# Expert rows summed by TensorE through diagonal tiles in PSUM, with u and v rows joined in one gather

**Profiler page.** One profiled execution on the slowest core, in us unless ns is written; L12 is line 12 of the kernel. 1 busy time (PEld: TensorE's weight loads), 2 busy tenths in 40 slices (PEclk: granted clock), 3 DMA queues, 4 the chain that ended last, 5 costly groups with the idle time before them and its releaser, 6 DMA issues.

```text
span 1910.6 us, 13844 instructions
## 1 busy us (share of the span) xinstructions
PE 577.6 (30%) x2340; PEld 366.9 (19%) x2340; DVE 1608.2 (84%) x2874; ACT 211.6 (11%) x369; POOL 1248.2 (65%) x1163
## 2 busy tenths in 40 slices
PE   7989300243700431435610143432730000000000
PEld 3547100221700210212610011221530000000000
DVE  3118899979889979997889979997899998988887
ACT  2201100101100110200100110210110000000000
POOL 0004777776746757677756775677766777777775
PEclk9999655566855666657765576756875555555555
DMA  9878998899997999999998999999999788998997
GB/s 353 298 266 311 412 358 297 327 394 377 406 386 282 346 411 412 372 359 413 413 399 296 319 409 412 378 342 413 410 410 334 271 326 316 330 339 308 339 337 269
DMA packets 170279, 675.84 MB, mean 354 GB/s; under 512 B 20720, under 2 KB 20720, under 8 KB 154608
## 3 DMA queue, kind: packets, MB, share of 16 engines
q0 software_dynamic: 147456, 536.94, 74.5%
q1 hardware_dynamic: 22768, 138.30, 18.2%
HBM read 674.12 MB, written 1.05 MB: 353 GB/s over the span
## 4 chain that ended last, share of the span: by engine, by line
issue 40%; DVE 27%; DMA 13%; POOL 9%; PE 8%; DVEq 1%; ACT 1%; POOLq 0%; SPq 0%; ACTq 0%
DMA v_ring<-in_peer_v,staged 10%; DVE junk L1027 6%; DVE h L1043 6%; POOL u_ring L362 5%; PE ps L416 4%; POOL v_ring L362 4%; DMA u_ring<-in_peer_u,staged 2%; PE ps L501 2%; DVE one_hot L992 1%; DVE one_hot L999 1%; DVE key_ab L1002 1%; DVE pair_i L960 1%; DVE pair_i L957 1%; DVE pair_s L959 1%; DVE pair_s L956 1%
## 5 line engine op out<-in xcount | busy, mean ns | idle before, releaser
L362 POOL DMA_INDIRECT u_ring<-in_peer_u,staged x512 | 597.4, 1167 | 299.0 <-issue 135.1
L1043 DVE SCALAR_TENSOR_TENSOR h<-v_ring,coef,h 128x1024 f32<-128x1024 f32 x512 | 661.4, 1292 | 48.8 <-DMA v_ring<-in_peer_v,staged 45.2
L362 POOL DMA_INDIRECT v_ring<-in_peer_v,staged x512 | 577.5, 1128 | 169.7 <-issue 154.2
L1027 DVE SCALAR_TENSOR_TENSOR junk<-xf,u_ring 128x1024 f32<-128x1024 f32 x512 | 628.0, 1227 | 53.9 <-DMA u_ring<-in_peer_u,staged 44.4
L416 PE MATMUL ps<-w_ring,xT 128*128 128x512 f32 (+1 forms) x608 | 273.7, 609 | 216.0 <-ACT sig L643 81.7
L416 PEld LDWEIGHTS ps<-w_ring,xT 128*128 128x128 f32 x608 | 121.2, 203 | 362.3 <-issue 138.9
L351 POOL COPY staged<-ids 128x8 int32 (+1 forms) x128 | 71.9, 562 | 179.3 <-DVE ids L1005 162.4
L710 ACT ACT_TABLE_LOAD x46 | 59.0, 1283 | 751.2 <-DVE junk L1027 751.0
L538 PE MATMUL ps<-xT,w_ring 128*128 128x128 f32 x1024 | 126.5, 289 | 4.5 <-ACT xT L688 4.5
L538 PEld LDWEIGHTS ps<-xT,w_ring 128*128 128x128 f32 x1024 | 125.1, 205 | 6.1 <-ACT xT L688 6.1
L422 PE MATMUL ps<-ident,xf 128*128 128x128 f32 x64 | 14.2, 395 | 307.7 <-DVE xf L853 307.7
(11 more groups left out here) (132 smaller groups left out, 679.2 us busy)
## 6 DMA issues: line engine op xcount, KB each, us to landing
w_ring<-in_w_halves SPq DMA_DIRECT2D x116, 1024.0 KB, 8.4
u_ring<-in_peer_u,staged POOLq DMA_INDIRECT x512, 7.0
v_ring<-in_peer_v,staged POOLq DMA_INDIRECT x512, 6.7
w_ring<-in_w_halves SPq DMA_DIRECT2D x8, 512.0 KB, 10.1
v_ring<-in_w_halves SPq DMA_DIRECT2D x4, 1024.0 KB, 9.0
keysT<-in_keys_t SPq DMA_DIRECT2D x2, 1024.0 KB, 9.4
h<-in_x SPq DMA_DIRECT2D x2, 512.0 KB, 7.1
gain_mix<-in_norm_mix_g SPq DMA_DIRECT2D x2, 512.0 KB, 8.9
```

Of the source, the lines that this page charges most:

```text
L362: pool.indirect_dma_start(out=ring[:, i % RING, :], out_offset=None, in_=table, in_offset=bass.IndirectOffsetOnAxis(ap=staged[:, which, pa ...
L1027: vec.scalar_tensor_tensor(out=junk[:, :], in0=xf[e % BLOCKS][:, :], scalar=1.0, in1=u_ring[:, i % RING, :], op0=ALU.mult, op1=ALU.mult, a ...
L1043: vec.scalar_tensor_tensor(out=hb[:, :], in0=v_ring[:, i % RING, :], scalar=coef[:, bass.ds(vw * UNIT + i, 1)], in1=hb[:, :], op0=ALU.mult ...
```

**Old kernel.**

- median of 3 runs: 1916.72 us (1910.55 to 1917.53)
- profiled execution, its own time: 1912.4 us
- span in the profile: 1910.6 us
- PE / PEld busy: 577.6 us (30%) / 366.9 us (19%)
- VectorE (DVE) busy: 1608.2 us (84%)
- ScalarE (ACT) busy: 211.6 us (11%)
- GpSimd (POOL) busy: 1248.2 us (65%)
- bytes moved, mean rate: 675.84 MB, 354 GB/s
- mean granted TensorE clock: 0.637

**Task.**

```python
def peer(xn, w_query, sub_keys, u_tab, v_tab):
    q = (xn @ w_query).reshape(B, S, PEER_HEADS, PEER_KEY_DIM)
    ...
    sc, idx = lax.top_k(cand, PEER_TOPK)
    ...
    experts = ia * PEER_N_KEYS + ib
    gates = jax.nn.softmax(sc, axis=-1).astype(xn.dtype)
    ...
    def block(args):
        xt, et, gt = args
        u = jnp.take(u_tab, et, axis=0)
        h = jax.nn.gelu(jnp.einsum('td,tkd->tk', xt, u), approximate=False)
        v = jnp.take(v_tab, et, axis=0)
        return jnp.einsum('tk,tkd->td', gt * h, v)

    h = h + merged @ w_out[l]
    h = h + peer(rms_norm(h, norm_ffn_g[l]), peer_w_query[l], peer_sub_keys[l], peer_u[l], peer_v[l])
```

**Patch.** The u and v tables are joined on the host into rows of 8 KB, and one gather for each pick brings both into a ring of nine slots, with indices straight from the table of expert numbers. For all picks but the last four of a step, ScalarE writes a 128x128 tile with the coefficients on its diagonal, and TensorE multiplies it with the v row into two PSUM banks, in which they add up over the step; VectorE adds those banks to h once. Coefficients are made in groups of four, and v follows u by five picks. Routing is cut in pieces between picks, TensorE's dense work is cut by groups of picks, and all loops are written out. The gMLP branch and two query chunks move to other PSUM banks.

```diff
-UNIT = 8
-UNITS = PICKS // UNIT
-LAG = 2
-RING = 8
-TURNS = UNIT // RING
+GROUP = 4
+GROUPS = PICKS // GROUP
+TOTAL = STEPS * PICKS
+RING = 9
+LAG = 5
+DIAGS = 5
+RECENT = 32
+LAST_GROUP = GROUPS - 1
+ACC_AT = 3
 WSLOTS = 4
...
+def on_pe(n):
+
+    return n % PICKS // GROUP != LAST_GROUP
+
+
+def pe_picks(n):
+
+    return sum(on_pe(i) for i in range(n))
+
+
...
-        u_ring = sb("u_ring", [P, RING, DM])
-        v_ring = sb("v_ring", [P, RING, DM])
+        diag = sb("diag", [P, DIAGS, P])
+        uv_ring = sb("uv_ring", [P, RING, 2, DM])
...
+        acc = ps[:, 6 * BANK:8 * BANK]
...
+            for n in range(TOTAL):
+                if n % TOPK == 0:
+                    pool.wait_ge(ids_ready, n // TOPK + 1 if n < R_PICKS else n // R_PICKS + R_HEADS)
+                if n == RING - WSLOTS:
+                    pool.wait_ge(w_used, EARLY[-1] + 1)
+                if n >= RING:
+                    old = n - RING
+                    if on_pe(old):
+                        pool.wait_ge(vpe_used, pe_picks(old + 1))
+                    else:
+                        pool.wait_ge(v_used, old + 1 - pe_picks(old + 1))
                 pool.indirect_dma_start(
+                    out=uv_ring[:, n % RING, :, :].rearrange("p t d -> p (t d)"), out_offset=None, in_=peer_uv,
+                    in_offset=bass.IndirectOffsetOnAxis(ap=ids[:, n:n + 1], axis=0),
+                ).then_inc(uv_landed[n % RING], 16)
...
+            def v_picks(e, first, last):
+
+                for n in range(e * PICKS + first - LAG, e * PICKS + last - LAG):
+                    if n < 0 or not on_pe(n):
+                        continue
+                    block, c = divmod(n, PICKS)
+                    i = pe_picks(n)
+                    if c == 0 and block > 0:
+                        pe.wait_ge(acc_taken, block)
+                    pe.wait_ge(diag_ready, i + 1)
                     for j in range(2):
+                        mm = pe.matmul(acc[:, j * BANK:(j + 1) * BANK], diag[:, i % DIAGS, :],
+                                       uv_ring[:, n % RING, 1, j * BANK:(j + 1) * BANK],
+                                       start=(c == 0), stop=(c == PICKS - GROUP - 1))
+                    mm.then_inc(vpe_used, 1)
...
+                if e > 0:
+                    v_picks(e, 0, 8)
                     xm_transposes(d)
-                    project_in(d, range(Q, GB1 + 1))
-                qk_transposes(d)
+                    v_picks(e, 8, 9)
+                    project_in(d, (Q,))
+                    v_picks(e, 9, 12)
+                    project_in(d, (KV,))
+                    v_picks(e, 12, 14)
+                    project_in(d, (ZU,))
+                    v_picks(e, 14, 17)
+                    project_in(d, (ZV,))
...
                 scores(d)
+                v_picks(e, 35, 37)
                 spatial(d)
+                v_picks(e, 37, 43)
                 probs_transposes(d)
+                v_picks(e, 43, 45)
                 probs_values(d)
                 gmlp_branch(d)
+                v_picks(e, 45, 49)
                 attn_branch(d)
+                v_picks(e, 49, 54)
                 project_out(d)
+                v_picks(e, 54, 66)
+                xf_transposes(d)
+                query(d, 0)
+                v_picks(e, 66, 70)
+                sides(d, 0)
+                query(d, 1)
+                v_picks(e, 70, 75)
+                sides(d, 1)
+                query(d, 2)
+                v_picks(e, 75, 79)
+                query(d, 3)
+                v_picks(e, 79, 83)
+                sides(d, 2)
+                sides(d, 3)
+                v_picks(e, 83, PICKS)
...
+                assert first % GROUP == 0 and last % GROUP == 0
+                for g in range((e * PICKS + first) // GROUP, (e * PICKS + last) // GROUP):
+                    c0 = g * GROUP % RECENT
+                    act.wait_ge(u_used, (g + 1) * GROUP)
+                    act.activation(acts[:, c0:c0 + GROUP], dots[:, c0:c0 + GROUP], ACT.Gelu).then_inc(gelu_done, 1)
+                    for i in range(GROUP):
+                        if not on_pe(g * GROUP + i):
+                            continue
+                        k = pe_picks(g * GROUP + i)
+                        act.wait_ge(coef_ready, g + 1)
+                        if k >= DIAGS:
+                            act.wait_ge(vpe_used, k - DIAGS + 1)
+                        act.activation(diag[:, k % DIAGS, :], ident[:, :], ACT.Copy,
+                                       scale=coef[:, c0 + i:c0 + i + 1]).then_inc(diag_ready, 1)
...
+            def v_settled(n):
+
+                vec.wait_ge(v_used, n - pe_picks(n))
+
+            def take_acc(e):
+
+                hb = h[e % BLOCKS]
+                v_settled((e + 1) * PICKS + ACC_AT - LAG)
+                vec.wait_ge(vpe_used, pe_picks((e + 1) * PICKS))
+                link(vec.tensor_tensor(hb[:, :], hb[:, :], acc, ALU.add))
+                vec.sem_inc(acc_taken, 1)
...
+            def route_among(d, r, e, p, step):
+
+                heads = slice(r * R_HEADS, (r + 1) * R_HEADS)
+                for s in range(R_SIDES):
+                    side_top(d, r * R_SIDES + s)
+                    picks(e, p + s * step, p + (s + 1) * step)
+                p += R_SIDES * step
+                head_top(r * R_HEADS)
+                picks(e, p, p + step)
+                head_top(r * R_HEADS + 1)
+                picks(e, p + step, p + 2 * step)
+                split_pairs(heads)
+                match_places(heads)
+                picks(e, p + 2 * step, p + 3 * step)
+                weigh_places(heads)
+                picks(e, p + 3 * step, p + 4 * step)
+                make_ids(d, heads)
+                picks(e, p + 4 * step, p + 5 * step)
                 gate(d, r)
...
+            def coefficients(g):
+
+                c0, g0 = g * GROUP % RECENT, g % GROUPS * GROUP
+                vec.wait_ge(gelu_done, g + 1)
+                vec.tensor_tensor(coef[:, c0:c0 + GROUP], acts[:, c0:c0 + GROUP],
+                                  gates[g // GROUPS % BLOCKS][:, g0:g0 + GROUP], ALU.mult).then_inc(coef_ready, 1)
+
+            def u_pick(n):
+
+                row = uv_ring[:, n % RING, 0, :]
+                vec.wait_ge(uv_landed[n % RING], 16 * (n // RING + 1))
+                vec.scalar_tensor_tensor(out=row, in0=xf[n // PICKS % BLOCKS][:, :], scalar=1.0,
+                                         in1=row, op0=ALU.mult, op1=ALU.mult,
+                                         accum_out=dots[:, n % RECENT:n % RECENT + 1]).then_inc(u_used, 1)
+
+            def v_pick(n):
+
+                e, c = n // PICKS, n % RECENT
+                before = n - pe_picks(n)
+                vec.wait_ge(coef_ready, n // GROUP + 1)
+                if before > 0:
+                    vec.wait_ge(v_used, before)
+                hb = h[e % BLOCKS]
+                vec.scalar_tensor_tensor(out=hb[:, :], in0=uv_ring[:, n % RING, 1, :], scalar=coef[:, c:c + 1],
                                          in1=hb[:, :], op0=ALU.mult, op1=ALU.add).then_inc(v_used, 1)
 
+            def picks(e, first, last):
+
+                for n in range(e * PICKS + first, e * PICKS + last):
+                    if n < TOTAL:
+                        u_pick(n)
+                    v = n - LAG
+                    if v >= 0:
+                        if v % GROUP == 0:
+                            coefficients(v // GROUP)
+                        if not on_pe(v):
+                            v_pick(v)
...
+                if e > 0:
+                    picks(e, 0, ACC_AT)
+                    take_acc(e - 1)
+                    picks(e, ACC_AT, LAG)
+                    v_settled(e * PICKS)
+                    norm_begin(h[b], xf[b])
+                    picks(e, LAG, 6)
+                    vec.wait_ge(mix_in, 16 * 2)
+                    norm_end(h[b], xf[b], gain_mix, xm_ready)
+                    picks(e, 6, 7)
+                    route_among(e, 2, e, 7, 1)
+                    picks(e, 16, 18)
+                    rope(d)
+                    picks(e, 18, 19)
+                    route_among(e, 3, e, 19, 1)
+                    picks(e, 28, 30)
+                    layer_norm_begin(d)
+                    picks(e, 30, 33)
+                    layer_norm_end(d)
+                    picks(e, 33, 36)
                 softmax_args(d)
+                picks(e, 36, 41)
                 spatial_gate(d)
+                picks(e, 41, 46)
                 attention_out(d)
+                picks(e, 46, 52)
                 merge(d)
+                picks(e, 52, 62)
                 add_mixer(d)
+                picks(e, 62, 65)
+                ffn_norm_end(d)
+                picks(e, 65, 74)
+                route_among(d, 0, e, 74, 2)
+                picks(e, 92, 95)
+                route_among(d, 1, e, 95, 2)
+                picks(e, 113, PICKS)
...
```

(174 more changed lines are left out.)

282 lines of the change are left out of this document (99 added, 183 removed).

**Estimate beforehand.** The prediction took the transfer queues to bound the kernel once expert rows stream, with no engine over 1300 us. About 1740 us of queue busy time plus 60 us idle gave 1800 us, range 1715 to 1880.

**Outcome.** The kernel now needs 2.0% more time.

The changed kernel takes 1961.8 us (median of four runs, 1939.0 to 1969.1) against 1916.0 us for the kernel before (four runs). The ratio is 1.0205, with an interval of 1.011 to 1.030: slower by 1 to 3%. It leaves out the longest of the four runs, which counts as a slow one; the median of the other three is 1956.8 us. The profiled execution took 1939.0 us, the shortest of the four, so the profiles lie 27 us apart where the medians lie 41 to 46 us apart. Its span is 1937.2 us, and the mean granted TensorE clock rose from 0.637 to 0.91.

What follows compares the result with a forecast made beforehand.

Steps and rivals of the forecast that it cites:

- the queues' busy time would shrink from 1771 to about 1740 us: Transfer queues over the whole kernel: no fewer bytes move, but half as many descriptors, so busy time shrinks little, to about 1740 us.
- the transfer queues bound the kernel once rows stream: Once expert rows stream, gathers and weights set the pace: 92.7% of the span, share 0.97 from 700 to 1100 us.
- Of 139 us in which they were not busy I keep about 60: Queue idle time: about 60 us remain, for the start before routing, first routing stretches and the last norm.
- the strongest way to slower: Four of nine slots in flight, rows freed behind dense pieces: 51 pieces, 4 us each, add 200 us; slower had chance 0.12.
- 992 matmuls of 723 ns, 717 us: TensorE's added row sums: 992 matmuls of 512 columns, 717 us on an engine busy for 578 us.
- VectorE would be relieved of some 640 us: 496 of 512 additions of 1292 ns leave VectorE: 641 of its 1608 us, leaving it near 970.
- 600 forecast: GpSimd's busy time with the gathers halved: from 1248 us to some 600, for 512 gathers at 1167 ns.
- The gain in the last step: Tail without weights, paced by GpSimd at about 3.1 us per pair of rows: about 40 us to gain.

**Why the prediction was wrong.**

I forecast 1800 us (1715 to 1880), faster with a chance of 0.83; the kernel takes 1962 us, 1 to 3% slower than before. Point by point:

- That the queues' busy time would shrink from 1771 to about 1740 us came out (1742 us), but no working stood behind the 30 us, so the close hit is luck. The busy time is no fixed term either: it was 1697 us with a lag of four and 1787 us with a ring of eight, for the same bytes.
- That the transfer queues bound the kernel once rows stream held for the kernel before (0.97 of their time in a dense step) but not for the changed one: 0.93 there, and 0.91 in the last step.
- The step that failed is the idle time of the queues: "Of 139 us in which they were not busy I keep about 60". Measured are 196 us. I took it that queues run full when no engine is near full, and did not work out whether enough gathers are in flight to fill them. That idle time, 136 us more than forecast, is nearly the whole miss of 139 us in the profiled run (1939 against 1800).
- The main cause of the measured outcome is that a lag of five picks leaves only four of the nine slots of the joined ring for gathers in flight, since a joined row keeps its slot until its v part is summed. With the lag alone cut from five to four, the kernel took 1790.8 us, 7% faster than before, and the queues' idle time fell to 97 us (they were busy for 94.6% of 1794.0), at 395 GB/s instead of 354 in a stretch without dense work. With a ring of eight alone it took 2326 us. With ring and lag both one smaller, so again four in flight, it took 1946 us, within the runs of the change itself (1939 to 1969). Time follows ring minus lag: three 2326 (one run), four 1946 to 1962, five 1791. With VectorE doing all sums, so that nothing hangs on TensorE, it does so too: four 1938, five 1852.
- Why the kernel before was not hurt by a lag of 16 picks is read from its program and was not tried: it gathered v apart from u and 16 picks later, so that a u slot came free right after its dot and no v slot was held over the lag. Joining the rows turned the lag from a delay into held buffer: 8 KB a partition for every pick of lag.
- Slots come back in bursts. Coefficients are made for four picks at once, and only after the second u dot of the next group, whose gathers VectorE must await in order. In one turn of the last step, where no dense work runs, the cycle from one such point to the next was 11.56 us for four picks. Over that step a pick took 2.97 us, and 2.66 us with a lag of four.
- I had named this mechanism as the strongest way to slower, with five slots waiting for coefficients, but put its cost (200 us, 4 us for each dense piece) on TensorE's program order, and gave slower a chance of 0.12. Leaving out half of the dense matmuls took 29 us off picks 0 to 384 (1372 to 1343 us), one slot more in flight took 103 us off (1269 us), and with no row summed on TensorE they still took 1366 us. So in that form it is the smaller part. The last step, which has no dense pieces, showed the shortage too (378 against 338 us).
- TensorE's share was mis-sized. I reckoned 992 matmuls of 723 ns, 717 us, but that row of the profile has the 723 ns of one traced instruction. The trace has 1984 matmul instructions, 995 us, since one fp32 matmul of the program is two in the trace. TensorE had room (77% busy), but each row's matmuls lie in the loop that frees the slot.
- That VectorE would be relieved of some 640 us was near (1608 to 1021 us, 970 forecast), and GpSimd's 568 us too (600 forecast); but the relief helped only once the ring allowed it. With joined rows and VectorE doing all sums the kernel took 1938 us at a lag of five and 1852 us at a lag of four; TensorE's sums gave 61 us at a lag of four and nothing at five (1938 against 1957 us).
- The gain in the last step, where GpSimd had been the pacer, was foreseen as some 40 us. It came to 15 us (393 to 378 us for the last 127 picks) and to 55 us with a lag of four (338 us). Counted from the last step's first u dot to the end of the span it was 35 us (428 to 393): 20 us of that come from v sums that trail the u dots by 5 picks instead of 16, which the forecast did not count.

What stays open: how the loss of the first three steps shares out between the short ring and the dense pieces. By u dots it is 59 us (picks 0 to 384 took 1313 us before, 1372 after, 1269 with a lag of four); by the end of the third step's last v sum it is 38 us (1521 to 1559), as the u dots ran further ahead before. One freed slot recovers it all and more, and with VectorE summing at a lag of five most of it stays (1366 us); with the ring of eight the same picks took 1650 us, more than the loop alone explains. Not tried were a deeper ring at a lag of five, and TensorE at full clock throughout: in the turn of 11.56 us its first row ran at half clock and took 3.4 us instead of 1.7, and that row lies in the loop.

**What to carry to other kernels.**

Before joining two transfers that are used at different times, count the slots in flight as ring minus lag, and set the loop from use to next landing, divided by that number, against the pace that the queues need; here one slot more was worth 9% and one slot fewer cost 19%. Relieving an engine gave nothing here while the queues idled on a buffer loop, so look at the idle share of the bottleneck, and at who waits for the slot, before sizing a gain by busy times. Where a lag in program order holds buffers, first try a shorter one; here four instead of five was enough, and three was not tried.

**What the runs showed of the hardware.**

- The fp32 matmuls of 128x128 by 512 columns appear as two instructions, and their weight loads start 0.43 us apart at full clock and 0.86 us apart at half: in a burst of 16 of them at 1753.86 us, before which TensorE had been idle for 5.41 us, the first weight loads start 0.86 us apart (1754.87, 1755.73) and later ones 0.43 us (1757.26, 1757.69). The granted clock was 0.50 from 1754 to 1757 us and 1.00 from 1758 to 1760 us; these are the two levels, 1.2 and 2.4 GHz. So the first row of this burst, four such instructions, cost 3.4 us where later ones cost 1.7 us, and it is the row on which the next gather waits. Not every burst begins so: in the next one, at 1765.42 us after 2.85 us of idle time, the loads are 0.43 us apart from 1765.96 us on. The Trainium skill, "FP8 and Floating Point Precision", section "TensorE Precision Notes", states that true FP32 takes four passes through the array; four passes of 512 columns at 2.4 GHz, taken as one column a cycle, are an estimated 0.85 us, and the trace agrees with 2 times 0.43 us.
- Gathers of 8 KB rows alone kept up 395 GB/s at a queue share of 0.98 with ring minus lag at five, 346 and 354 GB/s at 0.91 with four, and 271 GB/s at 0.72 with three. The forecast had taken four transfers of 1 MB to be enough.
- In one turn, shown below, a gather issued at 573.61 us by GpSimd, over 1.76 us, was met by its u dot at 579.99 us, 4.6 us behind the end of its issue and 6.4 us behind its start. The queues were nearly empty: their share was 0.02 from 575 to 576 us. The Trainium skill, "DMA: Bandwidth & Descriptors", section "Anatomy of one DMA — SWDGE (gpsimd) path", gives about 2.0 us and the bytes over 436 GB/s for one such transfer; for 1.05 MB that is an estimated 4.4 us. The trace agrees from the end of the issue (4.6 us); with the 1.76 us of the issue itself it has 2.0 us more.

```profile
573.61 1.76 POOL L379 DMA_INDIRECT uv_ring<-in_peer_uv,ids  x1 [4.73 <-issue]
...
579.99 1.23 DVE L1153 SCALAR_TENSOR_TENSOR uv_ring<-xf,uv_ring 128x1024 f32<-128x1024 f32 x1 [2.43 <-DMA uv_ring<-in_peer_uv,ids]
```
